# Copying the unchanged state histories in 120- and 128-partition pieces, issued behind the parameter loads of the SSM setup

## The chip, the cores and the metric

One Trainium2 chip, all eight of its cores. Every core runs the same program on its own share of the data; the cores exchange nothing. The time is device microseconds of the slowest core. Before the change it is 3071.43 us (median of 2 runs, 3071.03 and 3071.83).

## What is computed

One inference step of a two-layer decoder, for eight prompts (2048 tokens and 16 meta tokens each, one prompt per core) and 128 single-token samples (16 per core). Each layer has a pooling branch and an S5 state-space (SSM) branch, merged by gates, and then a convolutional feed-forward part. Cut to what matters for the change:

```python
def pool_mixer(u, hist, start_pos, w_grp, scale):
    ext = jnp.concatenate([hist.astype(u.dtype), u], axis=1)
    ...
    return y.astype(u.dtype), ext[:, -POOL_HIST:]          # POOL_HIST = 15 rows of 512

def ssm_mixer(u, h0_re, h0_im, A_re, A_im, log_dt, B_re, B_im, C_re, C_im, D_skip):
    dt = jnp.exp(log_dt)[:, None]
    ab_re = jnp.exp(A_re * dt) * jnp.cos(A_im * dt)
    ab_im = jnp.exp(A_re * dt) * jnp.sin(A_im * dt)
    ...   # associative scan over the sequence, y = Re(C h) + D u

def conv_ffn(h, hist, w_up, conv_w, conv_b, w_down):
    ext = jnp.concatenate([hist.astype(g.dtype), g], axis=1)
    ...
    return out, ext[:, -(CONV_W - 1):]                     # 2 rows of D_FF = 2816
```

A sample brings one new token. So its new pooling history is 14 rows of the old one and one new row, and its new convolution history is one old row and one new row. The old rows are copied from input to output unchanged; that copy is what the change is about. Per core and layer it is 16 samples of 15 x 512 and of 2 x 2816 float32.

## The kernel before

The program is written through a small recording layer, `Sched`. `S.op` and `S.dma` append an instruction to the list of one engine, in the order of the Python code. Each names the keys that it reads and writes, and the layer turns them into semaphore waits. Nothing is reordered afterwards. A DMA counts on the semaphore of its key. A wait on a DMA's semaphore always asks for the highest value issued so far on it:

```python
        if isinstance(src, tuple):
            val = max(val, self.dma_sem[src[1]][1])
```

All the copies to the outputs share one key, `outs`. An instruction on SyncE's queue (SP) that waits holds back all that stand behind it there.

The tokens are worked on in three blocks of 688 columns, the last with the 16 samples behind them. `gen()` is the whole program:

- It loads `vecs`, `ident`, `maskt` and `invc` on SP.
- For each layer it copies the histories: a load into `stgA` (16 partitions, 14 x 512), a store to `o_psh`, a load into `stgB` (16 partitions, 1 x 2816), a store to `o_csh`. Each store waits for its load, and layer 1 uses the same two buffers again.
- `fence(["stgA", "stgB"])` is a one-column memset on VectorE (DVE) that waits for the readers of the two buffers, since the SSM setup uses the same addresses (the "zone").
- `load_x(0, TBP)` loads the first block of x, eight DMAs on SP.
- `setup_ssm()` loads the constants `kk` and `cc`, and for each layer `sA`, `sB`, `sC`; from them ScalarE (ACT) and DVE work out the powers of the state matrix, and with TensorE (PE) the tables `Toep`, `Bin`, `Cout`, `Er`, `Ei` that all blocks use. Layer 1 uses the same buffers, so its three loads wait on SP until layer 0 has read them. It ends with a fence.
- Then come the three blocks, each through two `layer()` calls and `final_out()`. Weights are loaded on GpSimd's queue (POOL), the first of them behind the fence that ends the setup.

Of the kernel before, what the change touches and what calls it, by code (L numbers as in the profile page):

```python
# [6 lines left out]
F32 = mybir.dt.float32  # L7
# [10 lines left out]
L = 2  # L18
DFF = 2816
# [162 lines left out]
def I_act(out, a, func, **kw):  # L182
    return lambda e: e.activation(out=out, in_=a, func=func, **kw)  # L183
# [18 lines left out]
def I_memset(out, v):  # L202
    return lambda e: e.memset(out, v)
# [45 lines left out]
def build_program(stage=99, limit=None):  # L249
    nc = bass.Bass("TRN2", target_bir_lowering=False)  # L250

    def chk(n):
        if stage < n:
            raise StopGen()

    dram_in = lambda n, s, dt=F32: nc.dram_tensor(n, list(s), dt, kind="ExternalInput").ap()
    dram_out = lambda n, s, dt=F32: nc.dram_tensor(n, list(s), dt, kind="ExternalOutput").ap()
# [14 lines left out]
    sp_raw = dram_in("sp_raw", [L, 16, 15, 512])  # L272
    sc_raw = dram_in("sc_raw", [L, 16, 2, DFF])
# [6 lines left out]
    y_allT = dram_out("y_allT", [D, NTOK])  # L280
    o_pp = dram_out("o_pp", [128, L, 4, 15])
    o_psn = dram_out("o_psn", [128, L, 4, 16])
    o_psh = dram_out("o_psh", [L, 16, 14, 512])
    o_hp = dram_out("o_hp", [128, L, 2, 16])
    o_hs = dram_out("o_hs", [128, L, 2, 16, 16])
    o_cp = dram_out("o_cp", [128, L, FT, 2])
    o_csn = dram_out("o_csn", [128, L, FT, 16])
    o_csh = dram_out("o_csh", [L, 16, 1, DFF])
    scr1 = nc.dram_tensor("scr1", [512, 8, 102], BF16, kind="Internal").ap()
    scr2 = nc.dram_tensor("scr2", [512, 8, 102], BF16, kind="Internal").ap()  # L290

# [1 line left out]
    S = Sched(nc, es)  # L293
    A = Alloc(nc)
# [24 lines left out]
    zone = A.cur  # L319
# [20 lines left out]
    h0s, _o = A.at("h0s", [128, 2, 16, 16], F32, A.off["sg0"])  # L340
    hs_new, _o = A.at("hs_new", [128, 2, 16, 16], F32, _o)
    assert _o <= A.off["sg0"] + A._sz([128, 3, NTM // 2], F32)
    ysg = []
    _o = A.off["Hp"]
    for i in range(2):
        t, _o = A.at("ysg%d" % i, [128, NTM], F32, _o)
# [15 lines left out]
    for i in range(2):  # L362
        t, cur = A.at("gS%d" % i, [128, 2 + NTM], F32, cur)
        gS.append(t)
    cbf = []
    for i in range(2):
        t, cur = A.at("cb%d" % i, [128, NTM], F32, cur)
        cbf.append(t)
    gcb = []
    for i in range(2):  # L370
        t, cur = A.at("gc%d" % i, [128, NTM], F32, cur)
        gcb.append(t)
    vS = []
    for i in range(2):
        t, cur = A.at("vS%d" % i, [128, NTM], F32, cur)
        vS.append(t)
    wD = []
    for i in range(2):
        t, cur = A.at("wD%d" % i, [128, FT, 128], BF16, cur)
# [6 lines left out]
    for i in range(2):  # L386
        t_, _ = A.at("tok_in%d" % i, [128, D], F32, cur2)
        tok_in.append(t_)
        t, cur2 = A.at("ystg%d" % i, [128, D], F32, cur2)
        ystg.append(t)  # L390
    stgA, _o = A.at("stgA", [16, 14, 512], F32, zone)
    stgB, _o = A.at("stgB", [16, 1, DFF], F32, _o)
    cur3 = zone
    zoff = {}

# [28 lines left out]
    BTib, _o2 = A.at("BTib", [128, 16, 128], BF16, _o2)  # L424
    ec0_ap = Z1[:, :, 0:CH]
    eci_ap = Z2[:, :, 0:CH].bitcast(I32)
    assert max(mix_end, ffn_end, cur2, cur3) <= A.top, (mix_end, ffn_end, cur2, cur3, A.top)
    ZONE = "ZONE"

# [65 lines left out]
    def fence(extra=()):  # L495
        S.op("dve", [lambda e: e.memset(T1[:, 0, 0:1], 0.0)], reads=[], writes=list(extra) + [ZONE])  # L496
        phase[0] += 1
        W.new_phase()

    def gen():  # L500
        bank_i[0] = 0
        phase[0] = 0
        S.dma("sp", vecs[:], vecs_d, writes=["vecs"])
        chk(0)
        S.dma("sp", ident[:], ident_d, writes=["ident"])
        S.dma("sp", maskt[:], mask_d, writes=["maskt"])
        S.dma("sp", invc[:], invc_d, writes=["invc"])
        chk(0.2)
        S.op("dve", [I_memset(ones[:], 1.0), I_memset(epsb[:], 1e-6), I_memset(Hend[:], 0.0),
                     I_memset(uhist[:], 0.0), I_memset(ghist[:], 0.0), I_memset(hinit[:], 0.0)],  # L510
             writes=["ones", "epsb", "Hend", "uhist", "ghist", "hinit"])
        chk(0.4)
        for l in range(L):
            S.dma("sp", stgA[:], sp_raw[l, :, 1:15, :], reads=[ZONE], writes=["stgA"])
            S.dma("sp", o_psh[l], stgA[:], reads=["stgA", ZONE], writes=["o_psh"], key="outs", out_final=True)
            S.dma("sp", stgB[:], sc_raw[l, :, 1:2, :], reads=[ZONE], writes=["stgB"])
            S.dma("sp", o_csh[l], stgB[:], reads=["stgB", ZONE], writes=["o_csh"], key="outs", out_final=True)
        chk(0.6)
        fence(["stgA", "stgB"])
        chk(1)  # L520
        load_x(0, TBP)
        setup_ssm()
        chk(2)
        for b in range(NBLK):
            nt = TBP + (NSM if b == NBLK - 1 else 0)
            chk(3)
            for l in range(L):
                layer(b, l, nt)
                chk(9 if b == 0 else 10 + b - 0.5 + 0.1 * l)
            final_out(b, nt)  # L530
            chk(10 + b)

    def setup_ssm():
        S.dma("sp", kk[:], kvec_d, writes=["kk"])
        S.dma("sp", cc[:], cvec_d, writes=["cc"])
        for l in range(L):
            S.dma("sp", sA[:], ssmA_d[:, l], writes=["sA"])
            S.dma("sp", sB[:], ssmB_d[:, l], writes=["sB"])
            S.dma("sp", sC[:], ssmC_d[:, l], writes=["sC"])
            dt_, lrd, lid, r1 = t16[0], t16[1], t16[2], t16[3]  # L540
            S.op("act", I_act(dt_[:], sA[:, 2, :], AF.Exp), reads=["sA"], writes=["dt"])
            S.op("dve", [I_tt(lrd[:], sA[:, 0, :], dt_[:], ALU.mult)], reads=["sA", "dt"], writes=["lrd"])
# [21 lines left out]
                 reads=["pk0e", "cos", "sin"], writes=[SK + "a"])  # L564
            S.op("dve", [I_cp(sm[:, 3, :], PWr[:, :, 1]), I_cp(sm[:, 4, :], PWi[:, :, 1]),
                         I_cp(sm[:, 5, :], PWr[:, :, 10]), I_cp(sm[:, 6, :], PWi[:, :, 10])],
                 reads=["PWr", "PWi"], writes=[SK + "b"])
# [73 lines left out]
            for gp0 in range(0, 16, 2):  # L641
                pt, pkey = pbank()
                fns = []
                for a in range(2):
                    gp = gp0 + a
                    o = pt[:, a * 256:(a + 1) * 256]
# [6 lines left out]
                     reads=[pkey, "maskt"], writes=["Toep%d_%d" % (l, g0)])  # L653
            chk(1.6)
            for ri_, BTx in enumerate((BTr, BTi)):
                for gp0 in range(0, 16, 4):
# [3 lines left out]
                    dst = Bin[l][:, 2 * gp0:2 * gp0 + 8, ri_, :]  # L660
                    S.op("act", [I_acp(dst, pt[:].rearrange("p (g n) -> p g n", g=8))], reads=[pkey],
                         writes=["Bin%d_%d_%d" % (l, ri_, gp0)])
        allk = ["sA", "sB", "sC", "kk", "cc", "dt", "lrd", "lid", "lid0", "pk0", "pk0e", "pk1", "pki", "pk2", "pk2f", "sin", "pk4",
                "pki2", "pk5", "pk5f", "cos", "PWr", "PWi", "eci", "eci2", "ec0b", "E0t", "E0r", "E0f", "E0t2", "E0f2", "E1t", "E1r", "E1f", "E1t2", "E1f2",
                "den0", "ta0", "den1", "den", "nr", "ta1", "tb1", "qr0", "qr", "ta2", "tb2", "qi0", "qi", "Z1", "Z2",
                "bbr", "bbi", "BTr", "BTi", "Ccr", "Cci", "RCr", "RCn", "RCbr", "RCbn", "RCbr2", "RCbn2", "BTrb", "BTib"]
        fence(allk)

    def halves(nt):
        h = nt // 2  # L670
# [2 lines left out]
    def load_x(b, nt):  # L673
        t0 = b * TBP
        for m in range(KT):
            S.dma("sp", xT[:, m, 0:nt], x_tT[m * 128:(m + 1) * 128, t0:t0 + nt], writes=["xT%d" % m], key="xload")
# [412 lines left out]
    def final_out(b, nt):  # L1089
        t0 = b * TBP  # L1090
        nb = b + 1
        for m in range(KT):
            if m % 2:
                S.op("act", [I_acp(yT[:, m, 0:nt], xT[:, m, 0:nt])], reads=["xT%d" % m, ZONE], writes=["yTm%d" % m])
            else:
                S.op("dve", [I_cp(yT[:, m, 0:nt], xT[:, m, 0:nt])], reads=["xT%d" % m, ZONE], writes=["yTm%d" % m])
            if nb < NBLK:
                nt2 = TBP + (NSM if nb == NBLK - 1 else 0)
                S.dma("sp", xT[:, m, 0:nt2], x_tT[m * 128:(m + 1) * 128, nb * TBP:nb * TBP + nt2], writes=["xT%d" % m], key="xload")
        hv_ = norm_stats(nt, src=yT, skey="yTm%d")  # L1100
        for hi, (c0, n) in enumerate(hv_):
            S.op("dve", [I_recip(rstd[:, c0:c0 + n], rt[:, c0:c0 + n])], reads=["rt%d" % hi, ZONE], writes=["rstd%d" % hi])
        for m in range(KT):
            st, sk = ysg[m % 2], "ysg%d" % (m % 2)
            S.op("dve", [I_stt(st[:, c0:c0 + n], yT[:, m, c0:c0 + n], V(V_NF + m), rstd[:, c0:c0 + n], ALU.mult, ALU.mult) for (c0, n) in hv_],
                 reads=["yTm%d" % m, "rstd0", "rstd1", "vecs", "HpZ", ZONE], writes=[sk])
            S.dma("sp", y_allT[m * 128:(m + 1) * 128, t0:t0 + nt], st[:, 0:nt], reads=[sk], writes=["y_all"], key="outs", out_final=True)
        fence()
# [3 lines left out]
    S.calls = 0  # L1112
    try:
        gen()
    except StopGen:
        pass
    S.dry = False
    S.calls = 0
    try:
        gen()  # L1120
    except StopGen:
        pass
# [78 lines left out]
def assemble_core(r):  # L1201
    f32 = np.float32
    o = {}
    y_all = np.ascontiguousarray(r["y_allT"].T)
    o["y_prompt"] = y_all[NMETA:NPR]
    o["y_sample"] = y_all[NPR:NTOK][:, None, :]
    o["pool_p"] = r["o_pp"].transpose(1, 3, 2, 0).reshape(L, 15, 512)
    a = r["o_hp"].reshape(2, 64, L, 2, 16).transpose(2, 3, 4, 0, 1).reshape(L, 2, 32, 64)
    o["re_p"], o["im_p"] = a[:, 0], a[:, 1]
    o["conv_p"] = r["o_cp"].transpose(1, 3, 2, 0).reshape(L, 2, DFF)  # L1210
    new_row = r["o_psn"].transpose(1, 3, 2, 0).reshape(L, NSM, 1, 512)
    o["pool_s"] = np.concatenate([r["o_psh"], new_row], axis=2)
    a = r["o_hs"].reshape(2, 64, L, 2, 16, NSM).transpose(2, 3, 5, 4, 0, 1).reshape(L, 2, NSM, 32, 64)
    o["re_s"], o["im_s"] = a[:, 0], a[:, 1]
    newc = r["o_csn"].transpose(1, 3, 2, 0).reshape(L, NSM, 1, DFF)
    o["conv_s"] = np.concatenate([r["o_csh"], newc], axis=2)
    return o


# [16 lines left out]
```

How the kernel before makes its waits and increments, by code:

```python
            def f(e):  # L147
                for waits, fns, inc in ops[eng_name]:
                    for sem, val in waits:
                        e.wait_ge(sem, val)
                    ins = None
                    for fn in fns:
                        ins = fn(e)
                    ins.then_inc(inc[0], inc[1])
                if eng_name == "sp":
                    for sem, val in finals.values():
                        e.wait_ge(sem, val)
```

## Time and profile before

| | before |
|---|---|
| median of 2 runs | 3071.43 us |
| the profiled execution, its own time | 3072.18 us |
| its span, first to last instruction, slowest core (core 2) | 3070.6 us |
| spans of the eight cores | 3039.1 to 3070.6 us |
| PE busy | 1817.4 us (59%) |
| DVE busy | 1468.2 us (48%) |
| ACT busy | 873.5 us (28%) |
| POOL busy | 498.3 us (16%) |

The span of the profiled execution is 1.6 us shorter than its time. The busy shares are averages over stages that differ: in the first 54 us no engine computes anything but a few memsets, up to about 232 us DVE sets the pace of the setup, and the three blocks follow. In the profile's names a digit at the end of a buffer's name is left out, so `stgA` stands as it is while `t16_3` is `t` and `scr1` is `scr`. SPq is SyncE's queue, where the DMAs are issued; a DMA's row on SPq is its issue, and the time to landing is given apart.

### The profile page before, as it was taken

How to read it: one execution, taken by the hardware profiler on the slowest of the kernel's cores; microseconds unless marked ns; L12 is line 12 of the kernel's file. 1: busy time of each engine (PE TensorE's matmuls, PEld its weight loads, DVE VectorE, ACT ScalarE, POOL GpSimd, SP SyncE). 2: the span in 40 equal slices, each digit the busy share in tenths (PEclk: the TensorE clock that was granted, in tenths of full speed). 3: DMA queues.
4: the chain of work that ended last, by engine and by line, in shares of the span. 5: the costliest groups of instructions: out<-in, count | busy, mean ns of one | idle time of the engine just before them, and what ended most of it. 6: DMA issues, size and time to landing. Idle time of an engine off the chain costs nothing.

```text
span 3070.6 us, 38011 instructions; the slowest of 8 cores (3039.1 to 3070.6 us)
## 1 busy us (share of the span) xinstructions
PE 1817.4 (59%) x11600; PEld 1131.0 (37%) x11600; DVE 1468.2 (48%) x2699; ACT 873.5 (28%) x1529; POOL 498.3 (16%) x562
## 2 busy tenths in 40 slices
PE   0104198872479843489872779742477774197764
PEld 0102165541346521356441446421344442164442
DVE  2883555424455334555326455147355516454532
ACT  0213124411325222225330335030224403133421
POOL 0001032210123100123110223100122111022200
PEclk9957598986789966689885889866789986598897
DMA  4008499865889744699764899642888754378744
GB/s 93 7 0 75 21 96 100 86 63 44 53 88 109 81 103 46 40 101 96 76 61 39 82 88 105 69 104 38 70 91 78 73 57 60 37 83 87 72 43 71
DMA packets 728198, 213.91 MB, mean 70 GB/s; under 512 B 665280, under 2 KB 720064, under 8 KB 727872
## 3 DMA queue, kind: packets, MB, share of 16 engines
q0 software_dynamic: 614112, 168.33, 56.7%
q1 hardware_dynamic: 113888, 43.14, 10.6%
q8 instruction: 99, 1.62, 0.2%
q14 instruction: 99, 0.81, 0.1%
HBM read 359.84 MB, written 19.87 MB: 124 GB/s over the span
## 4 chain that ended last, share of the span: by engine, by line
PE 32%; DVE 24%; DMA 20%; ACT 10%; issue 8%; SPq 4%; DVEq 1%; ACTq 0%; POOL 0%; POOLq 0%
PE pb L195 32%; DVE cb L179 7%; DMA wD<-w_down 5%; DMA scr<-usT 5%; SPq L131 3%; ACT cb L183 3%; DMA scr<-Y 3%; DVE hT L179 3%; ACT gS L191 3%; DMA o_cp<-ghist 2%; DVE rstd L219 2%; DVE T L169 2%; DVE Z L169 2%; DMA y_allT<-ysg 2%; DVE Hp L169 1%
## 5 line engine op out<-in xcount | busy, mean ns | idle before, releaser
L195 PE MATMUL pb<-hT,wW 128*128 128x344 bf16 (+1 forms) x6528 | 1078.9, 323 | 197.0 <-ACT gS L191 91.6
L195 PEld LDWEIGHTS pb<-hT,wW 128*128 128x128 bf16 x6528 | 650.2, 101 | 611.6 <-issue 274.1
L195 PE MATMUL pb<-a_ff,wD 128*128 128x344 bf16 (+1 forms) x2112 | 356.7, 335 | 111.2 <-DMA wD<-w_down 53.5
L179 DVE SCALAR_TENSOR_TENSOR cb<-gS,vecs,cb 128x688 f32<-128x688 f32 (+1 forms) x308 | 256.9, 834 | 257.8 <-ACT cb L183 238.9
L195 PEld LDWEIGHTS pb<-a_ff,wD 128*128 128x128 bf16 x2112 | 219.2, 105 | 248.7 <-issue 121.6
L169 DVE TENSOR_TENSOR xT<-xT,pb 128x344 f32<-128x344 f32 (+1 forms) x192 | 99.0, 516 | 424.9 <-PE pb L195 424.9
L195 PE MATMUL pb<-gy,wG 128*128 128x344 bf16 (+1 forms) x768 | 135.3, 321 | 197.4 <-ACT gy L183 197.0
L118 POOL DMA_DIRECT2D wW<-w_in x72 | 63.4, 883 | 1016.4 <-PE pb L195 1016.4
L118 POOL DMA_DIRECT2D wW<-w_up x132 | 115.5, 875 | 611.8 <-PE pb L195 611.8
L183 ACT ACTIVATE gc<-cb 128x688 f32<-128x688 f32 (+1 forms) x132 | 103.1, 781 | 320.8 <-DVE ghist L187 314.2
L183 ACT ACTIVATE sg<-pb 128x344 f32<-128x344 f32 (+1 forms) x288 | 132.4, 460 | 214.6 <-PE pb L195 152.3
L169 DVE TENSOR_TENSOR a_ff<-gc,vS 128x688 bf16<-128x688 f32 (+1 forms) x132 | 116.3, 881 | 127.6 <-ACT gc L183 127.6
L183 ACT ACTIVATE sq<-xT 128x344 bf16<-128x344 f32 (+1 forms) x144 | 56.3, 482 | 400.8 <-DVE T L496 400.8
L195 PEld LDWEIGHTS pb<-gy,wG 128*128 128x128 bf16 x768 | 76.3, 100 | 240.4 <-issue 200.3
L191 ACT COPY gS<-pb 128x344 f32<-128x344 f32 (+1 forms) x264 | 118.8, 450 | 93.1 <-PE pb L195 48.8
L195 PE MATMUL pb<-RCbr,BTrb 128*128 128x256 bf16 x32 | 11.4, 373 | 213.9 <-ACT BTib L191 213.9
L191 ACT COPY vS<-pb 128x344 f32<-128x344 f32 (+1 forms) x264 | 121.9, 462 | 52.3 <-PE pb L195 52.3
L195 PE MATMUL pb<-sq,ones 128*128 128x344 bf16 (+1 forms) x240 | 61.4, 432 | 121.1 <-ACT sq L183 121.1
L195 PE MATMUL pb<-mg,wW 128*128 128x344 bf16 (+1 forms) x768 | 121.9, 324 | 15.8 <-DVE mg L169 15.8
L191 ACT CAST Y<-pb 128x344 bf16<-128x344 f32 (+1 forms) x48 | 22.3, 464 | 382.1 <-DVE T L169 264.9
L183 ACT ACTIVATE cb<-gS,vecs 128x688 f32<-128x688 f32 x132 | 130.3, 987 | 0.6 <-DVE gS L187 0.2
L195 PE MATMUL pb<-U,Toep 128*128 128x86 bf16 (+1 forms) x192 | 39.8, 264 | 150.3 <-DVE Hp L169 89.5
(147 smaller groups left out, 1946.0 us busy)
## 6 DMA issues: line engine op xcount, KB each, us to landing
wW<-w_up POOLq DMA_DIRECT2D x264, 256.0 KB, 5.6
wD<-w_down POOLq DMA_DIRECT2D x48, 704.0 KB, 8.9
wW<-w_in POOLq DMA_DIRECT2D x96, 256.0 KB, 6.3
wG<-w_glu POOLq DMA_DIRECT2D x96, 128.0 KB, 5.3
wW<-w_in POOLq DMA_DIRECT2D x24, 512.0 KB, 6.4
wW<-w_out POOLq DMA_DIRECT2D x24, 512.0 KB, 5.7
xT<-x_tT SPq DMA_DIRECT2D x16, 344.0 KB, 6.7
y_allT<-ysg SPq DMA_DIRECT2D x16, 344.0 KB, 2.2
```

The lines of the kernel that those rows point to most:

```text
L118: self.ops[eng].append((waits, [lambda e: e.dma_start(out=out, in_=in_)], (ent[0], 16)))
L131: self.ops[eng].append(([], [lambda e: e.dma_start(out=out, in_=in_)], (ent[0], 16)))
L169: return lambda e: e.tensor_tensor(out=out, in0=a, in1=b, op=op)
L179: return lambda e: e.scalar_tensor_tensor(out=out, in0=a, scalar=s, in1=b, op0=op0, op1=op1)
L183: return lambda e: e.activation(out=out, in_=a, func=func, **kw)
L191: return lambda e: e.copy(out=out, in_=a)
L195: return lambda e: e.matmul(out, lhsT=lhsT, rhs=rhs, start=start, stop=stop)
L219: return lambda e: e.reciprocal(out=out, in_=a)
```

## The change

The eight history DMAs and the fence behind them leave the start of `gen()`. A new function, `history_copies()`, issues the copies in twenty DMAs: per layer two loads and two stores of 120 rows of 512, two loads and two stores of 128 rows of 256, and one of each of 96 rows of 256. They alternate between two new buffers, `hstg0` and `hstg1` (128 partitions x 512, float32), which lie behind the setup's own buffers and share no address with them. The call stands in `setup_ssm()`, right behind the three parameter loads of layer 0. Full histories are now written (15 rows and 2 rows instead of 14 and 1), and the host drops the first row. The fence at the end of the setup also names the two buffers.

```diff
-    o_psh = dram_out("o_psh", [L, 16, 14, 512])
+    o_psh = dram_out("o_psh", [L, 16, 15, 512])
-    o_csh = dram_out("o_csh", [L, 16, 1, DFF])
+    o_csh = dram_out("o_csh", [L, 16, 2, DFF])
...
-    stgA, _o = A.at("stgA", [16, 14, 512], F32, zone)
-    stgB, _o = A.at("stgB", [16, 1, DFF], F32, _o)
+    hstg = []
...
+    for i in range(2):
+        t, cur3 = A.at("hstg%d" % i, [128, 512], F32, cur3)
+        hstg.append(t)
...
+    def history_copies():
+        spv = sp_raw.rearrange("l b r c -> l (b r) c")
+        opv = o_psh.rearrange("l b r c -> l (b r) c")
+        scv = sc_raw.rearrange("l b r (q c) -> l (b r q) c", c=256)
+        ocv = o_csh.rearrange("l b r (q c) -> l (b r q) c", c=256)
+        pieces = []
+        for l in range(L):
+            for r0 in (0, 120):
+                pieces.append((spv[l, r0:r0 + 120, :], opv[l, r0:r0 + 120, :], 120, 512))
+            for r0, n in ((0, 128), (128, 128), (256, 96)):
+                pieces.append((scv[l, r0:r0 + n, :], ocv[l, r0:r0 + n, :], n, 256))
+        for i, (src, dst, n, w) in enumerate(pieces):
+            hb, hk = hstg[i % 2], "hstg%d" % (i % 2)
+            S.dma("sp", hb[0:n, 0:w], src, writes=[hk])
+            S.dma("sp", dst, hb[0:n, 0:w], reads=[hk], writes=["o_hist"], key="outs", out_final=True)
...
-        for l in range(L):
-            S.dma("sp", stgA[:], sp_raw[l, :, 1:15, :], reads=[ZONE], writes=["stgA"])
-            S.dma("sp", o_psh[l], stgA[:], reads=["stgA", ZONE], writes=["o_psh"], key="outs", out_final=True)
-            S.dma("sp", stgB[:], sc_raw[l, :, 1:2, :], reads=[ZONE], writes=["stgB"])
-            S.dma("sp", o_csh[l], stgB[:], reads=["stgB", ZONE], writes=["o_csh"], key="outs", out_final=True)
-        fence(["stgA", "stgB"])
...
             S.dma("sp", sC[:], ssmC_d[:, l], writes=["sC"])
+            if l == 0:
+                history_copies()
...
-        fence(allk)
+        fence(allk + ["hstg0", "hstg1"])
```

The order of SP's instructions at the start of the program, as a difference (- before, + after; the number behind an x is how many of a kind follow one another):

```order
 L118 DMA maskt<-mask 128x128
 L118 DMA invc<-invc 128x64
-L118 DMA stgA<-sp_raw 16x7168
-L118 DMA o_psh<-stgA 16x7168
-L118 DMA stgB<-sc_raw 16x2816
-L118 DMA o_csh<-stgB 16x2816
-L118 DMA stgA<-sp_raw 16x7168
-L118 DMA o_psh<-stgA 16x7168
-L118 DMA stgB<-sc_raw 16x2816
-L118 DMA o_csh<-stgB 16x2816
 L118 DMA xT<-x_tT 128x688 x8
 L118 DMA kk<-kvec 128x304
```

The eight copies that stood ahead of the load of x are gone from there, and x follows the four small constant loads directly. The second place, still on SP, is behind the parameter loads of layer 0; the last three rows with a + are the end of the twenty copies, and sA and sB without a sign are the loads of layer 1:

```order
 L118 DMA sB<-ssmB 128x512
 L118 DMA sC<-ssmC 128x512
+L118 DMA hstg_158<-sp_raw 120x512
+L118 DMA o_psh<-hstg_158 120x512
+L118 DMA hstg_159<-sp_raw 120x512
+L118 DMA o_psh<-hstg_159 120x512
+L118 DMA hstg_158<-sc_raw 128x256
...
+L118 DMA o_csh<-hstg_158 128x256
+L118 DMA hstg_159<-sc_raw 96x256
+L118 DMA o_csh<-hstg_159 96x256
 L118 DMA sA<-ssmA 128x48
 L118 DMA sB<-ssmB 128x512
```

The twenty copies now stand between the parameter loads of layer 0 and those of layer 1. From the order of the keys it follows that every load from the third on waits for all stores issued before it: it writes a buffer that an earlier store reads, and a wait on `outs` asks for the highest value issued. Only the second load can be in flight beside the first store.

## Rows read from the trace of the kernel before

**Rows 1.** Spans and mean granted TensorE clock of three of the eight cores.

```profile
core 1: 3039.1 us, clock 0.814
core 2: 3070.6 us, clock 0.809
...
core 4: 3064.7 us, clock 0.807
```

**Rows 2.** The page: shares of the chain that ended last, by engine and by line.

```profile
PE 32%; DVE 24%; DMA 20%; ACT 10%; issue 8%; SPq 4%; DVEq 1%; ACTq 0%; POOL 0%; POOLq 0%
PE pb L195 32%; DVE cb L179 7%; DMA wD<-w_down 5%; DMA scr<-usT 5%; SPq L131 3%; ACT cb L183 3%; DMA scr<-Y 3%; DVE hT L179 3%; ACT gS L191 3%; DMA o_cp<-ghist 2%; DVE rstd L219 2%; DVE T L169 2%; DVE Z L169 2%; DMA y_allT<-ysg 2%; DVE Hp L169 1%
```

**Rows 3.** Timeline, 0 to 60 us: start, duration (us), engine, line, operation, idle before.

```profile
2.92 0.43 SPq L118 DMA_DIRECT2D stgA<-sp_raw  x1
9.72 0.33 SPq L118 DMA_DIRECT2D o_psh<-stgA  x1
10.09 0.42 SPq L118 DMA_DIRECT2D stgB<-sc_raw  x1
17.02 0.33 SPq L118 DMA_DIRECT2D o_csh<-stgB  x1
...
35.45 0.33 SPq L118 DMA_DIRECT2D o_csh<-stgB  x1
35.82 5.30 SPq L118 DMA_DIRECT2D xT<-x_tT  x8
38.72 0.06 DVE L496 MEMSET T<- 128x1 f32 x1 [37.03 <-DMA o_csh<-stgB]
...
42.72 1.02 SPq L118 DMA_DIRECT2D sA<-ssmA  x1
...
44.53 0.70 SPq L118 DMA_DIRECT2D sC<-ssmC  x1
53.39 1.28 ACT L183 ACT_TABLE_LOAD   x1 [53.39 <-DMA sA<-ssmA]
```

**Rows 4.** Chain of waits, 0 to 300 us: start, length (us), what.

```profile
2.92 6.72 DMA stgA<-sp_raw
...
20.10 6.25 DMA stgA<-sp_raw
26.41 5.75 DMA o_psh<-stgA
...
42.72 10.60 DMA sA<-ssmA
```

**Rows 5.** Timeline, 72 to 145 us, later rows of the setup (columns as in 3).

```profile
73.33 0.33 SPq L118 DMA_DIRECT2D sA<-ssmA  x1
...
102.09 0.33 SPq L118 DMA_DIRECT2D sC<-ssmC  x1
...
143.88 1.28 ACT L183 ACT_TABLE_LOAD   x1
```

**Rows 6.** Tile view of sA, up to 200 us.

```profile
DMA to landing us min/median/max: 1.6/6.1/10.6
```

**Rows 7.** Tile view of sC, up to 200 us.

```profile
DMA to landing us min/median/max: 2.7/6.4/10.0
```

**Rows 8.** DMA issues of the whole kernel: count, KB each, median us to landing.

```profile
h0s<-sth SPq DMA_DIRECT2D x2, 256.0 KB, 2.8
o_hs<-hs_new SPq DMA_DIRECT2D x2, 256.0 KB, 2.8
...
vecs<-vecs SPq DMA_DIRECT2D x1, 120.0 KB, 2.1
ident<-ident SPq DMA_DIRECT2D x1, 64.0 KB, 2.0
```

**Rows 9.** Busy time by stretch; at the end granted PE clock, DMA share, GB/s.

```profile
core 2: us, PE busy (x) PEld busy (x) DVE busy (x) ACT busy (x) POOL busy (x), PEclk, DMA share, GB/s
40.00:54.00 14.00, 0.00 (x0) 0.00 (x0) 0.00 (x0) 0.61 (x1) 0.00 (x0) 1.00 0.89 266
76.00:100.00 24.00, 0.00 (x0) 0.00 (x0) 23.27 (x12) 1.90 (x1) 0.00 (x0) 1.00 0.03 11
166.00:220.00 54.00, 0.00 (x0) 0.00 (x0) 49.95 (x27) 5.94 (x4) 0.00 (x0) 0.50 0.00 0
```

**Rows 10.** Waits from 232 us on: who waited for what, total, times, longest us.

```profile
POOL wG L118 <- DVE sq L169: 321.5, 4, 232.9
```

More of the change, by code:

```diff
@@ L1211, in assemble_core @@
     new_row = r["o_psn"].transpose(1, 3, 2, 0).reshape(L, NSM, 1, 512)
-    o["pool_s"] = np.concatenate([r["o_psh"], new_row], axis=2)
+    o["pool_s"] = np.concatenate([r["o_psh"][:, :, 1:15, :], new_row], axis=2)
     a = r["o_hs"].reshape(2, 64, L, 2, 16, NSM).transpose(2, 3, 5, 4, 0, 1).reshape(L, 2, NSM, 32, 64)
@@ L1215, in assemble_core @@
     newc = r["o_csn"].transpose(1, 3, 2, 0).reshape(L, NSM, 1, DFF)
-    o["conv_s"] = np.concatenate([r["o_csh"], newc], axis=2)
+    o["conv_s"] = np.concatenate([r["o_csh"][:, :, 1:2, :], newc], axis=2)
     return o
```

## The prediction

> **What bounds the kernel now.** I read four views in this order: the spans of the cores, the page's chain, the timeline of the first 60 us, and then the waits further on. The chain over the whole span names PE for 32%, DVE for 24%, DMA for 20% [rows 2]: no engine bounds the kernel alone, stages alternate. So what an edit is worth must be read where it acts, and this one acts only on the start and on the setup.
>
> At the start the chain is DMA and nothing else. The reader should see in the timeline that SP issues the first history load at 2.92 us and the first load of x at 35.82 us, and that between the two SP mostly waits [rows 3]: the first store waits for the first load, layer 1's loads wait for layer 0's stores, and each of these links is a whole transfer of 5.75 to 6.72 us [rows 4]. The loads of x, `kk`, `cc` and `sA` are queued behind them. `sA` of layer 0 is issued at 42.72 and lands 10.60 us later; that landing releases the first ACT instruction at 53.39 [rows 3, 4]. From there on DVE works nearly without a gap (23.27 us busy in a stretch of 24, 49.95 in one of 54), and the DMA engines are almost idle, 0.03 and 0.00 of their time [rows 9]. The first weight load on POOL comes at 232.9 us, released by DVE's work at the end of the setup [rows 10]. So the parameters' landing starts the setup and the end of the setup starts everything else. No stage after it waits for anything counted from the program's start.
>
> **The change, part by part.**
>
> 1. *Eight copies leave the front of SP's list.* The eight loads of x now follow `invc` directly, where the first history load stood: they are issued at 2.92 instead of 35.82 us, a shift of 35.82 - 2.92 = 32.9 us [rows 3]. What is behind them keeps its distances, as the same DMAs follow in the same order: `sA` issued at 42.72 - 32.9 = 9.8, landed at 20.4 instead of 53.3. The transfer rate of 266 GB/s in that stretch [rows 9] is shared with no other work before or after. The removed first fence was a 0.06 us memset at 38.72 [rows 3], under cover of the loads of x, so it is worth nothing. Gain: 32.9 us.
>
> 2. *Twenty copies are added between layer 0's parameter loads and layer 1's.* They delay nothing of layer 0. What is queued behind them on SP is `sA`, `sB`, `sC` of layer 1. Layer 1's `sA` was issued at 73.33, as soon as its readers allowed, and first used at 143.88 [rows 5]; it needs 1.6 us to land on an empty queue [rows 6]. After the shift its latest harmless issue is 143.88 - 32.9 - 1.6 = 109.4 us. How late do the copies end? SP comes to them at 44.53 + 0.70 - 32.9 = 12.3 us [rows 3]. The first load is queued behind `sC`, which lands 10.0 us after its issue [rows 3, 7], so at 44.53 + 10.0 - 32.9 = 21.6; 240 KB more at 266 GB/s [rows 9] take 0.9, so it lands at 22.5. Of the 19 others one load runs beside the first store; the 18 steps left are in series, 6 of 240 KB and 12 of 96 to 128 KB. The trace has no transfer of 120 partitions x 512 in this place. The nearest rows of many partitions on a quiet queue are 256 KB in 2.8 us, load and store alike, and 120 KB in 2.1 [rows 8]. With 0.1 us for SP to go on after each (o_psh is issued 0.08 us after stgA lands [rows 3, 4]): 6 x 2.8 + 12 x 2.1 + 18 x 0.1 = 43.8 us. The copies end at 22.5 + 43.8 = 66.3 us, 43 us before 109.4. Cost: nothing, hidden under layer 0's DVE work. The bounds of a step are 2.0 us (`ident`, 64 KB [rows 8]) and 6.72 us (the old load of 448 KB into 16 partitions [rows 4]). I take the rows of 128 partitions, since the new pieces have that shape and a third to half the size of the old. If the cover were gone and all of it lay on the path, it would cost its 44 us.
>
>    The Trainium skill speaks against this part: "DMA: Bandwidth & Descriptors", Rules for kernel authors, asks for few large transfers and 1 MiB each; its Anatomy of one DMA gives an estimate of 2.0 us plus bytes over 436 GB/s for each. By that page the twenty copies are about 20 x 2.0 + 2.6 MB / 436 GB/s = 46 us, against roughly 22 us for the old eight. The trace has the old eight at 33 us, 6.72 us for the load of 448 KB for which the page gives 3.1, so here the page and the row differ. More time in total, but in another place: the result would be the same.
>
> 3. *More bytes* (15 rows for 14, 2 for 1): they are in the steps above. *Two more keys in the last fence*: it waits for stores done about 130 us before, since DVE passes there at about 233 - 33 = 200. Nothing. *DVE, ACT and PE beside the copies*: their instructions in the setup are unchanged. DVE is the only one that could feel the traffic, with about 45 us of work beside it. From the rows nothing can be said of that in the setup, where there was no traffic. I take nothing; a tenth on those 45 us would be 4.5 us.
>
> Sum, against the profiled execution's own time: span 3070.6 - 32.9 = 3037.7, with the 1.6 us around it 3039.3. That execution (3072.18) stands 0.7 us above the median, so the median should be 3071.43 - 32.9 = 3038.5 us, 1.07% less. A measurement of this kernel can tell about 2% from no change, so that is "within 2%".
>
> **The rivals.**
>
> *The copies outlast their cover.* Layer 1 begins to wait when 18 steps take more than 109.4 - 22.5 = 86.9 us, 4.8 us each. For it: the old steps took 5.75 to 6.72 us [rows 4]. Against: those had 448 KB in 16 partitions. At 5.5 us a step the copies end at 22.5 + 18 x 5.6 = 123.3, 13.9 too late: 3052 us.
>
> *The same, to the other side.* At the upper bound, 6.72 + 0.08 = 6.8 us a step, they end at 22.5 + 122.4 = 144.9, so 35.5 us too late, and layer 1's setup starts that much later. The whole gain is eaten: 3071.4 - 32.9 + 35.5 = 3074.0, slower than before by 2.6 us. It decides the sign from 32.9 us late on, that is from (86.9 + 32.9) / 18 = 6.66 us a step.
>
> *The shift is not carried to the end.* The blocks start 33 us earlier against the clock that the chip grants and against the neighbours' traffic. Cores with identical work show mean clocks of 0.807 to 0.814 and spans of 3039.1 to 3070.6 us [rows 1]. Half a hundredth of clock, 0.6% of the 32% of the span that PE has on the chain [rows 2], is 0.006 x 983 = 6 us; the spread among the cores is 31 us. Against a large effect: all cores shift by nearly the same amount, so their phase to each other stays, and two runs lie within 0.8 us. If a third of the spread came in, the time would be 3028 or 3049 us.
>
> *The change doesn't do what it says*: if something other than SP's order held back the parameters, nothing would be gained, 3071. The row that puts the first ACT instruction on the landing of `sA` [rows 3] speaks against it.
>
> **How the numbers follow.** The forecast, 3038.5 within about 10 us: 0.82. Cover exceeded, 3045 to 3071: 0.06. Slower than before, about 3074: 0.02. Shift changed on the way by more than 10 us in either direction, without a cause in the setup: 0.08. No gain: 0.02. The range is that of the forecast and its nearest neighbours: down to 3028 by a third of the cores' spread, up to 3052 by the same, the 4.5 us of DVE and the mild form of the first rival. Faster by over 2% would need a time under 3010, 28 us beyond the whole gain: 0.02. Slower by over 2% needs over 3133: 0.01. The rest, 0.97, is within 2%.
>
> **What would show it.** In the changed profile: x issued on SP at about 2.9 us; the first ACT instruction at about 20.5 released by `sA`; the copies' last issue near 64 us with steps of 2 to 3 us; `sA` of layer 1 issued at about 66 and no wait of ACT for it, with its table load at about 111; the first weight load on POOL at about 201 (it was at 232.9 [rows 10]), and the span shorter by the same 33 us. A step of over 4.8 us, an ACT instruction of layer 1 released by the DMA of `sA`, or a distance between the first weight load and the end that differs from before by more than 10 us would prove me wrong.

## The result, and the profile after

| | before | after |
|---|---|---|
| median of all runs | 3096.6 us (10 runs) | 3045.28 us (11 runs) |
| ratio to before | | 0.988, 95% interval 0.984 to 0.992 |
| profiled execution, its own time | 3072.18 us | 3033.02 us |
| span of its slowest core | 3070.6 us (core 2) | 3031.5 us (core 6) |
| mean span of its eight cores | 3053.8 us | 3018.7 us |
| first load of x issued, mean of eight cores | 35.6 us | 2.9 us |
| first ACT instruction of the setup, mean | 53.4 us | 20.7 us |
| first weight load on POOL, mean | 233.4 us | 200.7 us |
| from there to the end, mean | 2820.5 us | 2818.1 us |

The changed kernel is faster by 1.2% (0.8 to 1.6). The medians hold disturbed runs too, which the ratio leaves out, so the ratio is the number to use. Three later measurements of the same program gave 0.983, 0.992 and 0.990 (below); the mean of the four is 0.988.

The spans of three cores after (the views are otherwise shown for core 2, so that they can be laid beside [rows 3] to [rows 10], which are core 2's):

```profile
core 2: 3021.9 us, clock 0.808
...
core 5: 2998.4 us, clock 0.810
core 6: 3031.5 us, clock 0.810
```

The timeline of core 2 after, with the columns of [rows 3]:

```profile
2.93 4.80 SPq L118 DMA_DIRECT2D xT<-x_tT  x8
...
9.21 0.53 SPq L118 DMA_DIRECT2D sA<-ssmA  x1
...
20.33 1.28 ACT L183 ACT_TABLE_LOAD   x1 [20.33 <-DMA sA<-ssmA]
...
22.20 0.34 SPq L118 DMA_DIRECT2D o_psh<-hstg  x1
...
22.59 0.41 SPq L118 DMA_DIRECT2D hstg<-sp_raw  x1
...
25.61 0.34 SPq L118 DMA_DIRECT2D o_psh<-hstg  x1
...
28.10 0.36 SPq L118 DMA_DIRECT2D hstg<-sc_raw  x1
...
58.75 0.33 SPq L118 DMA_DIRECT2D hstg<-sc_raw  x1
...
60.65 0.34 SPq L118 DMA_DIRECT2D o_csh<-hstg  x1
61.55 0.35 SPq L118 DMA_DIRECT2D sA<-ssmA  x1
```

x follows at 2.93 us, where the first history load stood; `sA` is issued at 9.21 and releases ACT at 20.33, against 42.72 and 53.39 [rows 3]. The first copy waits for its own load until 22.20. Then the copies go on one by one, load and store in turn, to the last issue at 60.65; layer 1's `sA` follows at 61.55. In [rows 5] it stood at 73.33, so even the absolute time at which it is issued is earlier than before. Its use, the table load of layer 1, has moved from 143.88 by 33.1 us:

```profile
110.81 1.28 ACT L183 ACT_TABLE_LOAD   x1
```

No releaser stands behind that row: ACT did not wait for the DMA. How long the copies took, core 2, 10 to 70 us (count, KB each, median us from issue to landing):

```profile
hstg<-sp_raw SPq DMA_DIRECT2D x4, 240.0 KB, 2.9
o_psh<-hstg SPq DMA_DIRECT2D x4, 240.0 KB, 2.4
...
hstg<-sc_raw SPq DMA_DIRECT2D x4, 128.0 KB, 2.0
o_csh<-hstg SPq DMA_DIRECT2D x4, 128.0 KB, 1.7
```

DVE was not slowed either. These are the stretches that answer to the last two of [rows 9], moved by 33 us; they hold 23.27 and 49.96 us of DVE work, as before (23.27 and 49.95), though the DMA engines are now 26% busy in the first of them:

```profile
43.00:67.00 24.00, 0.00 (x0) 0.00 (x0) 23.27 (x12) 1.90 (x1) 0.00 (x0) 1.00 0.26 73
133.00:187.00 54.00, 0.00 (x0) 0.00 (x0) 49.96 (x26) 6.03 (x4) 0.00 (x0) 0.50 0.00 0
```

The row that answers to [rows 10] has moved from 232.9 to 200.1 us, by 32.8:

```profile
POOL wG L118 <- DVE sq L169: 290.8, 4, 200.1
```

### The profile page after: what moved, and what is told of

Its sections match the earlier page's. It is cut to its first block, busy times and chain, and to the rows that moved or that the text cites. A ratio compares the mean times of both kernels' runs of the same rounds, so it can differ in the third digit from the quotient of the medians.

```text
span 3031.5 us, 38035 instructions; the slowest of 8 cores (2998.4 to 3031.5 us)
## 1 busy us (share of the span) xinstructions
PE 1809.0 (60%) x11600; PEld 1126.3 (37%) x11600; DVE 1471.6 (49%) x2698; ACT 873.5 (29%) x1529; POOL 498.1 (16%) x562
## 3 DMA queue, kind: packets, MB, share of 16 engines
q1 hardware_dynamic: 116312, 44.00, 10.7%
## 4 chain that ended last, share of the span: by engine, by line
PE 32%; DVE 25%; DMA 19%; ACT 11%; issue 8%; SPq 4%; DVEq 1%; ACTq 0%; POOL 0%; POOLq 0%
PE pb L195 32%; DVE cb L179 7%; DMA wD<-w_down 5%; DMA scr<-usT 4%; ACT cb L183 4%; DMA scr<-Y 3%; SPq L131 3%; ACT gS L191 3%; DVE hT L179 2%; DMA o_cp<-ghist 2%; DVE T L169 2%; DVE rstd L219 2%; DVE Z L169 2%; DMA y_allT<-ysg 2%; DVE Hp L169 1%
## 5 line engine op out<-in xcount | busy, mean ns | idle before, releaser
L195 PE MATMUL pb<-a_ff,wD 128*128 128x344 bf16 (+1 forms) x2112 | 349.9, 330 | 108.2 <-DVE a_ff L169 49.7
L195 PE MATMUL pb<-U,Bin 128*64 128x86 bf16 (+1 forms) x384 | 18.8, 270 | 172.1 <-DMA U<-scr 151.5
```

Of the source, the lines that this page charges most:

```text
L195: return lambda e: e.matmul(out, lhsT=lhsT, rhs=rhs, start=start, stop=stop)
```

## The experiments

All variants are made from the changed kernel. "First weight load" is the first issue of `wG` on POOL, the mean of the eight cores of the profiled execution; it is where the setup ends.

| kernel | layer 1's sA issued | first weight load | from there to the end | ratio to before (95%) |
|---|---|---|---|---|
| changed, first | 62.0 us | 200.7 us | 2818.1 us | 0.988 (0.984 to 0.992) |
| changed, second (a0) | 62.4 | 201.1 | 2822.0 | 0.983 (0.980 to 0.986) |
| new pieces, old place (e1) | 83.0 | 243.0 | 2823.0 | 0.999 (0.995 to 1.003) |
| 16 partitions, new place (e2) | 64.4 | 200.8 | 2827.8 | 0.986 (0.982 to 0.990) |
| no copies (e3) | 40.1 | 199.9 | 2831.9 | 0.988 (0.985 to 0.990) |
| changed, third (a1) | 62.5 | 201.1 | 2839.7 | 0.992 (0.989 to 0.995) |
| copies three times (e4) | 152.7 | 245.1 | 2840.0 | 1.004 (1.001 to 1.006) |
| sA and kk first (e7) | 62.1 | 183.5 | 2854.0 | 0.986 (0.982 to 0.989) |
| parameters before x (e6) | 62.1 | 190.4 | not comparable | none |
| before, against itself (n0) | 74.0 | 233.8 | 2862.2 | 0.999 (0.994 to 1.003) |
| changed, fourth (a2) | 63.1 | 201.4 | 2864.7 | 0.990 (0.983 to 0.997) |
| copies twice (e5) | 108.3 | 201.6 | 2869.3 | 0.987 (0.978 to 0.995) |
| sA and kk first, again (e8) | 62.5 | 183.4 | 2872.6 | 0.985 (0.979 to 0.990) |

a0 to e3 ran in one session, a1, e4, e6 and e7 in a second, n0, a2, e5 and e8 in a third; each is compared with the runs of before in its own session. All three sessions fell on the same chip, though the expectation of e8 below speaks of another.

**Is it the place or the shape?** The change does two things: it moves the copies, and it cuts them into pieces of 96 to 128 partitions. The theory gives the whole gain to the place. First the changed kernel again, as a neighbour to compare with.

> The changed kernel once more, beside the three variants of it on the same chip. If the whole effect is the earlier start of the setup, it is 33 us faster than before, ratio 0.989, and the first weight load on POOL comes at 200 to 202 us (before: 232 to 234). If part of the effect lies in the blocks, the ratio differs from 0.989 by more than its interval while that row stays at 200 to 202.

The first weight load came at 201.1 us, as expected. The ratio 0.983 is below 0.989 by more than its interval, which the expectation names as a sign of an effect in the blocks; a1 and n0 answer it.

The new pieces at the old place:

```diff
         chk(0.4)
+        history_copies()
         chk(0.6)
...
-            if l == 0:
-                history_copies()
```

> The twenty new copies stand where the old eight stood, ahead of the load of x; all else as changed. Theory (the place gives the gain): the changed kernel's copies take 39 us from the landing of the first load to the last issue, 2.2 us a step, so here x is issued at about 2.9 + 2.8 + 39.4 = 45 us, 9 us later than before the change and 42 later than with it: about 9 us slower than before (ratio 1.003). Rival (the shape of 96 to 128 partitions gives the gain, since it moves the bytes faster): the copies end earlier than the old 35.8 us and the kernel is faster than before.

Its timeline, slowest core:

```profile
2.92 0.49 SPq L118 DMA_DIRECT2D hstg<-sp_raw  x1
6.83 0.34 SPq L118 DMA_DIRECT2D o_psh<-hstg  x1
...
44.76 0.34 SPq L118 DMA_DIRECT2D o_csh<-hstg  x1
45.15 5.17 SPq L118 DMA_DIRECT2D xT<-x_tT  x8
...
63.23 1.28 ACT L183 ACT_TABLE_LOAD   x1 [63.23 <-DMA sA<-ssmA]
```

The twenty copies take from 2.92 to 45.15 us on SP, 42.2 us where the eight old ones took 32.9 [rows 3]. The setup starts at 63.23 and the first weight load comes at 243.0, 9.6 us later than before the change. So the new pieces by themselves make the front longer, not shorter: the rival of the shape falls. The kernel's time doesn't show those 9.6 us: the ratio is 0.999, and the 1.003 that would follow from them lies just above the end of its interval, 1.0025. Against the changed kernel of the same session, 0.999 - 0.983 = 0.016 or 49 us, with 42 expected. The new pieces also carry the full histories, 3.4 MB both ways against 2.6. At the 266 GB/s of [rows 9] those 0.85 MB are an estimated 3 of the 9.3 us, so by this estimate the twenty links in series would not beat the eight even without them.

The 16-partition shape at the new place. The buffers stand over a weight slot and `hT`, which nothing uses in the setup. The pooling histories go in loads of 5 rows (10 KB per partition) instead of 14:

```diff
+    stgA, _o = A.at("stgA", [16, 5, 512], F32, A.off["wW0"])
+    stgB, _o = A.at("stgB", [16, 1, DFF], F32, A.off["hT"])
...
+            for r0 in (0, 5, 10):
+                S.dma("sp", stgA[:], sp_raw[l, :, r0:r0 + 5, :], writes=["stgA"])
+                S.dma("sp", o_psh[l, :, r0:r0 + 5, :], stgA[:], reads=["stgA"], writes=["o_psh"], key="outs", out_final=True)
+            S.dma("sp", stgB[:], sc_raw[l, :, 1:2, :], writes=["stgB"])
+            S.dma("sp", o_csh[l], stgB[:], reads=["stgB"], writes=["o_csh"], key="outs", out_final=True)
```

> The copies keep the 16-partition shape (per layer three loads and stores of 5 rows of 512 and one of a row of 2816 for each sample, in buffers that the setup does not use) but stand at the new place. Theory (place): sixteen transfers in series of at most 6.7 us; by the old rows (448 KB in 6.7 us, 176 KB in 3.1) about 3.2 us for 160 to 176 KB, so they end at 22 + 15 x 3.3 = 72 us, ahead of the 109 us at which layer 1 would begin to wait: same time as the changed kernel, within 3 us. Rival (shape): most of the 33 us are lost again.

The first weight load comes at 200.8 us, against 201.1 for the changed kernel of the same session, and the ratios agree within their intervals (0.986 and 0.983). The place gives the whole gain with either shape. The transfers, 20 to 66 us:

```profile
o_psh<-stgA SPq DMA_DIRECT2D x6, 160.0 KB, 2.9
stgA<-sp_raw SPq DMA_DIRECT2D x5, 160.0 KB, 3.0
stgB<-sc_raw SPq DMA_DIRECT2D x2, 176.0 KB, 3.5
o_csh<-stgB SPq DMA_DIRECT2D x2, 176.0 KB, 3.1
```

A load of 160 KB into 16 partitions takes 3.0 us, one of 240 KB into 120 takes 2.9. The wide shape carries half as much again in the same time, and here that is worth nothing, since both end by 68 us, ahead of the 109 us of the prediction. What the small pieces do buy is room: they need two buffers of 2 KB per partition where the old load had one of 28 KB. e2 shows that they are not the only way to the new place.

**Do the copies cost anything where they are?** The call is left out, so the histories are not written.

> The histories are not copied at all; o_psh and o_csh stay unwritten. Theory (the copies are wholly hidden in the changed kernel): same time as the changed kernel within 3 us, first weight load on POOL at 200 to 202 us, and DVE's 2.29 us operations in the setup as long as beside the copies. Rival (the copies cost something by the way: a longer landing of sA, slower DVE or ACT, or the last fence): faster than the changed kernel by that much, seen as an earlier first weight load.

Two rows of core 2, with layer 1's `sA` issued as soon as its readers allow and its table load:

```profile
41.27 0.33 SPq L118 DMA_DIRECT2D sA<-ssmA  x1
...
111.20 1.28 ACT L183 ACT_TABLE_LOAD   x1
```

The first weight load comes at 199.9 us, 0.8 to 1.2 us earlier than in the changed kernel. `sA` lands 0.6 to 0.8 us earlier (the setup starts at 20.1 instead of 20.7 and 20.9), so most of the gain is this earlier start, and at most 0.4 us are left for anything that the copies do to DVE and ACT. DVE's instructions beside the copies are as long as without them. Its eight instructions of 128x2048 between 43 and 62 us take 2285 to 2293 ns in both kernels, and these are shorter ones, in the changed kernel and then without copies:

```profile
L169 DVE TENSOR_TENSOR Z<-sB,t x4: 420/424/426, 40.7 to 42.4; 128x256 f32<-128x256 f32 x4
```

```profile
L169 DVE TENSOR_TENSOR Z<-sB,t x4: 419/422/426, 41.7 to 43.4; 128x256 f32<-128x256 f32 x4
```

The ratio, 0.988, shows no gain over the changed kernel's 0.983 in the same session. The copies are hidden to within about 1 us.

**How far does the cover reach?** The copies are issued three times, and then twice:

```diff
             if l == 0:
-                history_copies()
+                for _ in range(3):
+                    history_copies()
```

> The twenty copies are issued three times in a row at the new place. Theory (they are free only under the cover of layer 0's setup): one round takes 41 us on SP, so layer 1's sA is issued at 62 + 82 = 144 us instead of 62, 35 us later than the 109 us at which waiting begins; ACT's table load of layer 1 is released by the DMA of sA at about 146, the first weight load comes at 235 to 236, and the time is that of before, plus or minus 5 us. Rival (copies at that place are free whatever their number, as the DMA engines are idle there): same time as the changed kernel.

Waits of core 6 in the stretch from 100 to 160 us (who for what, total, times, longest), and the row of ACT on the slowest core:

```profile
DVE t L169 <- ACT t L183: 47.4, 1, 47.4
ACT L183 <- DMA sA<-ssmA: 42.2, 1, 42.2
```

```profile
155.49 1.28 ACT L183 ACT_TABLE_LOAD   x1 [43.76 <-DMA sA<-ssmA]
```

ACT waits 43.76 us for the DMA of `sA`, the first weight load comes at 245.1 us, 44 later than with one round, and the ratio goes from 0.992 to 1.004 in the same session, 37 us. The mechanism is the theory's, the size is 9 us more: layer 1's `sA` is issued at 152.7 instead of 144. I had charged a further round 41 us; it takes (152.7 - 62.5) / 2 = 45, because a later round has twenty steps in series. In the first round two of them are covered: the first load lies behind the transfers queued ahead of it, and the second load runs beside the first store.

> The twenty copies twice in a row. By the run with three rounds a further round takes 45 us, so layer 1's sA is issued at 62 + 45 = 107 us, just ahead of the 109 us at which waiting begins. Theory (cover up to 109 us, then microsecond for microsecond): first weight load at 200 to 204 us, time of the changed kernel within 3 us. Rival (the copies cost in proportion to their number): half of what three rounds cost, first weight load at about 222.

`sA` is issued at 108.3 us, and the first weight load comes at 201.6, as with one round. On the slowest core, and on six others, ACT goes on without a wait; on core 3 it waits 1.28 us for the DMA of `sA`. The slowest core:

```profile
107.59 4.01 ACT L191 CAST Bin<-pb 128x512 bf16<-128x512 f32 x8 [6.74 <-PE pb L199]
111.62 1.28 ACT L183 ACT_TABLE_LOAD   x1
```

Forty copies are free and sixty cost 44 us: a cover of about 109 us, and behind it microsecond for microsecond (152.7 - 109 = 43.7). The wait on core 3 shows that 108.3 us is already at the edge.

**What is next in line?** If the landing of the parameters starts the setup, x should not stand ahead of them.

```diff
-        load_x(0, TBP)
         setup_ssm()
...
             if l == 0:
+                load_x(0, TBP)
                 history_copies()
```

> As changed, but the eight loads of x stand behind the parameter loads of layer 0 and ahead of the copies; x is first used after the setup, at 200 us. Theory (the landing of sA starts the setup, and the setup sets the pace to the first weight load): only 1.1 MB instead of 3.9 MB are queued up to sA, it lands at about 8 us instead of 20 to 22, the first weight load comes at 187 to 190 and the time is 12 us less than the changed kernel's. Rival (what is late next, the copies or x, takes the place): the first weight load stays near 200.

```profile
3.85 0.43 SPq L118 DMA_DIRECT2D sA<-ssmA  x1
...
5.27 6.91 SPq L118 DMA_DIRECT2D xT<-x_tT  x8
10.15 1.28 ACT L183 ACT_TABLE_LOAD   x1 [10.15 <-DMA sA<-ssmA]
```

`sA` releases ACT at 10.15 us instead of 20 to 22, and the first weight load comes at 190.4 us, 10.7 earlier than in the changed kernel of the same session; I had expected 12 and 187 to 190. There is no ratio for it, so the profile alone speaks here. The next version puts `sA` and `kk` at the very front, then `cc`, `sB`, `sC`, and the four small constants and x behind them.

> As the kernel with the parameters before x, but sA and kk are the first two DMAs of the program, then cc, sB, sC, then vecs, ident, maskt, invc and x. Theory: sA lands at about 3 us, the setup starts 17 to 19 us earlier than in the changed kernel, the first weight load comes at about 183 and the time is 17 us less than the changed kernel's. Rival: cc (688 KB, first used 8 us after the setup starts) or sB becomes the release of a DVE instruction, and a part of the last 5 us is lost to that wait.

```profile
1.07 0.39 SPq L118 DMA_DIRECT2D sA<-ssmA  x1
...
2.93 0.43 SPq L118 DMA_DIRECT2D sC<-ssmC  x1
...
3.64 1.28 ACT L183 ACT_TABLE_LOAD   x1 [3.64 <-DMA sA<-ssmA]
...
6.89 5.08 SPq L118 DMA_DIRECT2D xT<-x_tT  x8
```

`sA` is the first DMA and releases ACT at 3.64 us on this core, while x and the copies are still to be issued. The first weight load comes at 183.5 us, 17.6 before the changed kernel's. DVE does not wait for `cc`, though the expectation's rival allowed for it. In the third session:

> The kernel with sA and kk as the first two DMAs once more, beside the changed kernel on another chip: first weight load at 182 to 184 us, 17 us before the changed kernel's, and a ratio lower than the changed kernel's by 17 / 3085 = 0.0055 within the intervals.

183.4 us again. The ratios are 0.986 and 0.985, against 0.992 and 0.990 for the changed kernel in the same two sessions: lower by 0.0062 and 0.0052, by 0.0057 in the mean, which is 18 us of 3090. The intervals of the two kernels overlap in both sessions, so the ratios alone don't settle it; the earlier first weight load, 17.6 and 18.0 us in the two sessions, and the mean spans given with n0 agree with them. Against the kernel before, this version is faster beyond its interval both times.

**What can be told from no change?**

> The changed kernel beside the next three on one chip. Its profile again has the first weight load at 199 to 203 us. If the effect is the 32.9 us of the start alone, the ratio to before is near 0.989; the second measurement gave 0.983, which would be 19 us more. A ratio at 0.989 or above here speaks for scatter in the blocks, one at 0.983 again for something that the start does not explain.

0.992, and 201.1 us. The second measurement (0.983) lay on one side of the 0.989 that the start alone would give, this one lies on the other. By the expectation that speaks for scatter in the blocks, and against an effect that the start doesn't explain.

> The changed kernel a fourth time, beside the kernel before as a variant. From the start alone 0.989; the mean of the three ratios so far is 0.9876. First weight load at 199 to 203 us again.

0.990 and 201.4 us.

> The kernel before, measured against itself in the same way as the variants: what such a comparison calls no change. If its interval is about 0.4% wide to each side, as those of the variants are, and holds 1.000, a change of 1.07% can be told from none, and my sentence that only 2% can be told is the step that failed. If the ratio lies 0.5% or more away from 1, a single comparison cannot tell 1%, and the three ratios of the changed kernel (0.988, 0.983, 0.992) scatter for the same reason.

0.999, with an interval of 0.44% to each side that holds 1. So 1.2% stands clear of no change, and each of the four comparisons tells it: even the widest interval (0.983 to 0.997) ends below 1. The four ratios of the changed kernel scatter more than their intervals say (0.980 to 0.986 and 0.989 to 0.995 do not touch). One comparison lies 0.5% from the mean of the four, and that mean has a standard error of 0.2%. Where the scatter sits can be seen. The time from the first weight load to the end is 2820.5 us in the mean of the cores of before, and 2862.2 for the same program in the third session, where the changed kernel has 2864.7. So it moved by 42 us with time, on programs whose blocks are the same, while before and after differ by 2.5 within the session.

The record also has the spans of all eight cores for every run, and their mean is a finer measure than the slowest core alone. Taken over the runs that the ratios use, it is shorter than that of before in the same session by 42.3 us in a0, 27.6 in a1 and 31.6 in a2, in the mean 33.8; the first weight load of their profiles is about 32 us earlier than in the first profile of before. It is shorter by 34.5 us in e2, 31.8 in e3 and 35.7 in e5, and by 45.0 in e7 and 46.3 in e8, which is 17.4 and 14.7 more than the changed kernel in the same sessions. It is 0.3 us longer in e1 (its setup gives 9.6), 13.0 longer in e4 (its setup gives 11.7) and 1.7 shorter in n0. So this mean follows the first weight load to within about 10 us in every variant, and what strays is the blocks.

Cores of n0, and of a2 in the same session, two of each:

```profile
core 2: 3077.1 us, clock 0.808
...
core 4: 3107.6 us, clock 0.805
```

```profile
core 1: 3093.4 us, clock 0.800
...
core 4: 3047.5 us, clock 0.808
```

The kernel's time is that of the slowest core, and in the four profiles of the changed kernel that is core 6, 5, 4 and 1, 27 us above the mean of the eight in a1 and a2. The setup's end has a spread of 2 to 3 us among the cores of a run. What makes the blocks 42 us longer in one session was not looked for by any run and stays open. The clock explains little of it: in the mean of the cores 0.810 was granted in the first profile of before and 0.806 in n0, and on the 983 us that PE has on the chain in the prediction those 0.4% are an estimated 4 us.

## Why the prediction was right or wrong

The measured 3045.28 us lie in the range of 3028 to 3052; the forecast was 3038.5 and -1.07%, the ratio -1.2% with an interval that holds -1.07%, and the mean over the four comparisons is -1.18%. The mechanism was the one that was worked out. That the absolute time fell into the range was in part luck: the same program took 3069 to 3071 us in the runs of a1 that its ratio uses and 3081 to 3121 in those of a2, all above the range, and the kernel before was slower in those sessions too. But I called the outcome "within 2%" with 0.97 and said of that class that it cannot be told from no change. That was wrong: the kernel is faster, and measurably so.

- *Step 1, 32.9 us from the front.* Right. x moved from 35.6 to 2.9 us and the start of the setup from 53.4 to 20.7, 32.7 us in the mean of the cores. e1 shows it the other way round: with the copies at the front the setup starts 42.4 us later than in the changed kernel, and the copies are 42.2 us long on SP. One reading was wrong without harm: the links of the old chain were not all 5.75 to 6.72 us. The two stores of 176 KB and the second load of that size took 3.0 to 3.2 us, and the first load of 176 KB, issued at 10.09 beside the store of 448 KB, took 6.87. The 32.9 us don't hang on it, since they were read from the two issue times.
- *Step 2, the copies are covered.* Right, with 43.8 us predicted for the 18 steps. From 22.20 us to the last issue at 60.65 and 1.7 for its landing it is 40 us. The steps of 240 KB took 2.9 and 2.4 us where I had taken 2.8, those of 96 to 128 KB 2.0 and 1.7 to 1.8 where I had taken 2.1. The margin of 43 us was real: e5 ends just inside it, e4 outside, and both come out as the step says.
- *The deadline of 109.4 us.* Right to about 1 us: e5 issues at 108.3, and seven cores wait for nothing while one waits 1.28 us; e4 issues at 152.7 and waits 41 to 45.
- *Step 3, nothing for the bytes, the fence and DVE.* Right to about 1 us (e3).
- *The page "DMA: Bandwidth & Descriptors" of the Trainium skill.* Its Anatomy of one DMA gives the formula for DMAs issued on the gpsimd path, which the prediction doesn't say; the copies here are issued on SyncE's queue. The prediction put 2.6 MB into its formula for the twenty copies; they move 3.4 MB, so its 46 us should have been 48, a sentence on which nothing hung. The formula gives 2.6 us for 240 KB and the trace 2.9 and 2.4; for 448 KB into 16 partitions it gives 3.1 and the trace 6.72 [rows 4]. Its advice for few large transfers is borne out for total time, by the 9.3 us more of e1 for the small pieces; it does not decide here, because the place does.
- *The rival of the shift not carried through.* From the first weight load to the end the cores took 2820.5 us before and 2818.1 after. Of the mean span's 35.1 us, 32.7 come from the setup and 2.4 from the rest. The prediction's sign of being wrong, 10 us of difference in that stretch, is not a safe one: a1 and a2 lie 19 and 44 us from the first profile of before, with blocks of the same instructions. Whether those 2.4, or the gap from 1.07% to 1.18%, are more than scatter cannot be settled with these runs: the rest differs by 9.9 us between a0 and e3, whose blocks are the same instructions in the same session.
- *The step that failed*: "A measurement of this kernel can tell about 2% from no change, so that is 'within 2%'". It turned a worked-out gain of 32.9 us into the forecast of a change that can't be told from none. The comparison showed the opposite: 0.988 with an interval of 0.984 to 0.992, beside 0.999 with 0.994 to 1.003 for the kernel before against itself. The step took 2% for the resolution of a comparison without working it out. The runs put that at 0.3 to 0.7% to each side for one comparison, by its interval, with a further scatter of up to 0.5%; the mean of four has a standard error of 0.2%. A second statement erred the other way: "two runs lie within 0.8 us" stood as evidence that the time is steady. The two happened to agree: later runs of before gave 3078.34 and 3082.92 us beside them, those of the third session start at 3108.78, and the changed kernel's first ones lie from 3031.2 to 3059.32.

## What to carry to other kernels

Ask of a chain of DMAs at the start of a program not how to make it faster but who is queued behind it: on one queue, whatever starts the first long computation should be issued first, and copies that nobody waits for last. Such copies are free up to a deadline that can be read from the trace (the first use of what is loaded next on that queue, less its landing time), and they cost in full behind it. Small staging buffers can be worth having if they let a copy live beside a stage whose tiles fill the memory, even when small pieces take longer in total; here a larger buffer found a place as well (e2). And before calling a small gain "no change", measure the kernel against itself.

## What the runs showed of the hardware

- Copies into 16 partitions were slower for their bytes than copies into 120: 448 KB took 6.72 us [rows 4] and 160 KB 3.0, while 240 KB into 120 took 2.9. No pair of the same size was run.
- Stores to device memory landed a little sooner than loads of the same size from it: 2.4 against 2.9 us at 240 KB, 1.7 against 2.0 at 128 KB, in the changed kernel. In the kernel before, 256 KB took 2.8 us both ways [rows 8].
- DVE's instructions kept their length (424 and 422 ns, and 2285 to 2293 in both kernels) beside copies that kept the DMA engines 26% busy.
- The setup repeats to a microsecond in every session (first weight load of the changed kernel at 200.7, 201.1, 201.1 and 201.4 us), and what follows does not: 2818.1, 2822.0, 2839.7 and 2864.7 us.
